# Norm factor applied behind PSUM, token tiles transposed on landing, a ring of ten raw and two high-part buffers

## The chip, the cores and the metric

The kernel runs on the 8 cores of one Trainium2 chip, the same program on each core with other data. The time is the device time of the slowest core, in microseconds (us). Five engines of a core work side by side: TensorE (PE; its weight loads are PEld), VectorE (DVE), ScalarE (ACT), GpSimd (POOL) and SyncE (SP), which issues most transfers. They meet at semaphores only.

## What is computed

One inference step of one layer of an encoder: RMSNorm, one wide projection, a gated depthwise convolution beside sparse attention chosen by an indexer, a gated merge, a SwiGLU, a last RMSNorm. All of it is float32. What the change touches is the first norm and the projection:

```python
def _rms_norm(x, g):
    y = xf * lax.rsqrt(jnp.mean(xf * xf, axis=-1, keepdims=True) + EPS)
    return (y * g.astype(jnp.float32)).astype(x.dtype)
...
    h = _rms_norm(x, g_mix)
    z = h @ w_in
    a, b, q, k, v, qi, ki, wi, ga, gb = jnp.split(z, SPLIT_POINTS, axis=-1)
    u = a * jax.nn.sigmoid(b)
    ki = _layer_norm(ki, idx_ln_g, idx_ln_b)
```

D_MODEL is 2048, there are 16 heads of 128, and the hidden width is 5632. A core owns 64 tokens (a chunk of the prompt, or the sample's tokens) and needs keys and values of 256 tokens.

## The kernel before

**Work units.** Every core reads all weights once, 298 MB with its other inputs. The weights are cut into 277 units of 128 x 2048 numbers, 1 MB each (the unit of ki has 640 KB), and `make_plan` lists their order. The names: qi, ki for the indexer; q, k, v; cb and ca for the convolution's gate and value; ga and gb for the two gates; ao, co, o for the output projections; gate, up, down for the channel mixer. Units 0 to 3 are qi, 4 is ki, 5 the first k unit, 8 the second. Up to unit 116 heavy and light units alternate: mostly one k or v unit and two light ones (26 v, 27 and 28 q, 29 k; 90 v, 93 k; 108 v, 109 and 110 gb, 111 v), and from 35 to 74 a pattern of five: cb or ca, ga, k or v, cb or ca, ga (37 k, 40 cb; 49 ga, 52 v; 57 v). From 117 on all units are light: co, ao, o, then the channel mixer.

**Raw slots.** `w_raw` is a ring of RING_RAW = 9 slots in SBUF. SP's `load_unit` issues unit n as soon as `units_used`, which TensorE raises after each unit, says that unit n - 9 is done (L452 to 454). Other transfers stand in SP's queue between the units (`queue`, `queue_used`).

**Parts.** Units of SPLIT (ki, k, v, cb, ca; 49 of them) are multiplied as high and low parts in three matmuls. ScalarE's `high` copies `w_raw` to `w_hi` (L830, a ring of RING_HI = 3), VectorE's `low` writes `w_raw - w_hi` in place of the raw data (L1010). TensorE waits for both (L590, L591). The main loops of the two engines put them AHEAD = 4 units ahead:

```python
for n in range(N):            # ScalarE          for n in range(N):          # VectorE
    high(n + AHEAD)                                  for name, arg in after[n]: ...
    for name, arg in after[n]: ...                   low(n + AHEAD)
```

**Steps.** `after[n]` lists what follows unit n on each engine, in the same order everywhere: evacuations (`k`, `v`, `q`, ...), transposes, index scores (`idx`), `top`, `scores`, `probs_T`, `pv`, `o_T`, `u_T` (behind which GpSimd convolves), and `ln_mean`, `ln_var`, `ln_norm`. An engine works strictly through its own list, so a step that waits holds up all behind it. `scores` of the first pair stands at unit 37, `ln_var` at unit 108. The k evacuation (L1180, L1182) and v evacuation (L1189, L1190 on VectorE, L921 on ScalarE) are such steps; `ki_T` and `kiT` make the indexer's keys.

**The start.** Two tiles of 128 tokens land (`x_in`). ScalarE sums squares (L840) and takes the root (L842); VectorE's `diagonal` refines 1/root and writes it on a diagonal; TensorE's `x_transposed` multiplies the token tile by that diagonal, which transposes and scales in one (L581), the second tile behind unit 0. VectorE multiplies by the gain (L1045) and splits into `h_hi` and `h_lo` (L1052) with ScalarE (L852).

Of the kernel before, what the change touches and what calls it, by code (L numbers as in the profile page):

```python
# [10 lines left out]
P = 128  # L11
CHUNK = 64
CORES = 8
RING_RAW, RING_HI = 9, 3
AHEAD = 4
K_BUFS = 5
# [5 lines left out]
XT_AFTER = 0  # L22
# [40 lines left out]
def build(nc, a, o):  # L63
# [6 lines left out]
    DI, HI = 64, 16  # L70
# [25 lines left out]

    def follow(unit, step, arg=0):
        after[unit].append((step, arg))
# [59 lines left out]
    for p in range(K_BUFS):  # L158
        queue(at["k", p, 0] - 1, "load_keys", p)
# [25 lines left out]
    for m in range(4):  # L185
        use(("x", m), [X_BANKS[m]], ("h_scaled", m + 1))
    for n in range(N):
# [27 lines left out]
        if n == XT_AFTER:  # L215
            for m in range(4, 8):
                use(("x", m), [X_BANKS[m - 4]], ("h_scaled", m + 1))
        for step, x in after[n]:
            if step == "ki_T":
# [37 lines left out]
    with ctx:  # L257
# [43 lines left out]
        key_bias = sb("key_bias_sb", [P, SK])  # L301
        eps = sb("eps", [P, 1])
        stat = sb("stat", [P, 2])
        std, var, rstd, tmp = sb("std", [P, 2]), sb("var", [P, 2]), sb("rstd", [P, 2]), sb("tmp", [P, 2])
        bn, mv = sb("bn", [P, 2, 6]), sb("mv", [P, 2, 2])
# [3 lines left out]
        ssq = sb("ssq", [P, 2])  # L309
        bias = sb("bias", [P, SK])  # L310
# [81 lines left out]
        x_squared, x_std, x_rstd, x_T = sem("x_squared"), sem("x_std"), sem("x_rstd"), sem("x_T")  # L392
# [56 lines left out]
        def _(sp):  # L449
# [43 lines left out]
            steps = {"load_keys": load_keys, "load_values": load_values, "store_k": store_k, "store_v": store_v,  # L493
# [70 lines left out]
        def _(pe):  # L564
# [109 lines left out]
            def transposed(item, j, out, src, done_sem, count=4):  # L674
# [3 lines left out]
                done.then_inc(done_sem, 1)  # L678

# [122 lines left out]
            def hidden(j):  # L802
# [3 lines left out]
            steps = {"ki_T": ki_T, "kiT": kiT_, "qi_T": qi_T, "q_T": q_T, "idx": idx, "score": score_, "u_T": u_T,  # L806
                     "ln_mean": ln_mean, "ln_var": ln_var, "scores": scores, "probs_T": probs_T, "pv": pv,
                     "o_T": o_T, "m": m_, "x1": x1_, "g_final": g_final_, "act": hidden}
            x_transposed(1)
            for n in range(N):  # L810
                unit(n)
                if n == XT_AFTER:
                    x_transposed(0)
# [6 lines left out]
        def _(sc):  # L820
            fn = nc.scalar.activation

            def high(n):
                if n not in split_no:
                    return
# [10 lines left out]
            for t in (1, 0):  # L836
# [4 lines left out]
                sc.wait_ge(x_squared, 2 - t)  # L841
# [538 lines left out]
```

## Time and profile before

| | us |
|---|---|
| median of 3 runs | 912.14 (911.81 to 912.23) |
| the profiled execution | 915.14 |
| span of its slowest core (3) | 913.4 |
| spans of the other cores | 904.5 to 913.3 |

| engine (core 3) | busy us | share |
|---|---|---|
| TensorE, matmuls | 726.1 | 79% |
| VectorE | 192.5 | 21% |
| ScalarE | 156.3 | 17% |
| GpSimd | 115.9 | 13% |
| transfers | 299.74 MB, 328 GB/s | 97% |

The profile is of one execution, on its slowest core. A busy share is a mean over stages that have different limits, so the windows by stage say more than the table. The chain of work that ended last is followed back from the end: at each piece it names what released the next. Where it changes from one engine to the transfers, the limit changes. "idle before" in a timeline's brackets is the engine's idle time ahead of that instruction, with what ended it.

### The profile page before, as it was taken

The page shows a single profiled execution, that of the slowest core. Times are in us where ns is not written, and L with a number is a line of the kernel's source. Part 1 is how long each engine was busy: PE and PEld are TensorE (multiplying, and loading weights), DVE is VectorE, ACT ScalarE, POOL GpSimd, SP SyncE. Part 2 cuts the span into 40 slices and gives each one's busy share as a digit, 9 for nine tenths or more (in the row PEclk, how much of TensorE's full clock was granted, in tenths as well). Part 3 has the DMA queues.
Part 4 walks back from the last instruction along what each step waited for, and adds up shares of the span by engine and source line. Part 5 has one row for each costly group of instructions (what it writes and reads, how often), then busy time and mean ns, then how long its engine had stood idle before and what let it go on. Part 6 is the DMA issues. An engine that isn't in the chain of part 4 may idle for free.

```text
span 913.4 us, 8678 instructions; the slowest of 8 cores (904.5 to 913.4 us)
## 1 busy us (share of the span) xinstructions
PE 726.1 (79%) x3649; PEld 357.9 (39%) x3649; DVE 192.5 (21%) x273; ACT 156.3 (17%) x177; POOL 115.9 (13%) x132
## 2 busy tenths in 40 slices
PE   4889999999999999999866566676576666656665
PEld 3665567666676566664212111121121111111311
DVE  3344654544543323230101000000000000000001
ACT  4222224553433222250001000000000000000001
POOL 0000000005999960000000000000000000000000
PEclk9999999999999999999999999999999999999999
DMA  8999999999999999989999999999999999999993
GB/s 277 318 340 331 331 335 339 328 331 343 340 325 346 325 342 311 338 293 317 331 344 345 322 344 345 344 332 343 342 347 327 348 335 345 332 342 346 340 336 127
DMA packets 47351, 299.74 MB, mean 328 GB/s; under 512 B 7473, under 2 KB 10033, under 8 KB 11857
## 3 DMA queue, kind: packets, MB, share of 16 engines
q1 hardware_dynamic: 46449, 298.62, 97.2%
q10 hardware_dynamic: 864, 0.58, 0.2%
q8 instruction: 29, 0.48, 0.2%
q14 instruction: 9, 0.07, 0.0%
HBM read 297.46 MB, written 1.71 MB: 328 GB/s over the span
## 4 chain that ended last, share of the span: by engine, by line
DMA 51%; PE 46%; SPq 1%; DVE 1%; issue 1%; ACT 0%; DVEq 0%
DMA w_raw<-in_w_gate 15%; DMA w_raw<-in_w_up 14%; PE A L642 11%; DMA w_raw<-in_w_down 9%; DMA w_raw<-in_w_k 4%; PE H L621 4%; PE H L610 3%; PE H L623 3%; PE H L622 3%; PE B L642 3%; PE H L611 3%; PE H L612 3%; DMA w_raw<-in_w_gate_last 3%; DMA w_raw<-in_w_o 3%; DMA w_raw<-in_w_down_last 3%; PE H L662 2%
## 5 line engine op out<-in xcount | busy, mean ns | idle before, releaser
L662 PE MATMUL H<-w_raw,h_own 128*64 128x512 f32 x640 | 157.9, 616 | 88.3 <-DMA w_raw<-in_w_up 44.4
L1010 DVE TENSOR_TENSOR w_lo<-w_raw,w_hi 128x2048 fp32r<-128x2048 f32 (+1 forms) x49 | 114.1, 2329 | 101.5 <-ACT w_hi L830 101.3
L662 PEld LDWEIGHTS H<-w_raw,h_own 128*64 128x64 f32 x640 | 39.7, 138 | 205.0 <-DMA w_raw<-in_w_up 80.0
L830 ACT ACTIVATE w_hi<-w_raw 128x2048 fp32r<-128x2048 f32 (+1 forms) x49 | 92.9, 1898 | 153.4 <-DMA w_raw<-in_w_k 74.3
L642 PE MATMUL B<-w_raw,act 128*64 128x512 f32 x320 | 77.3, 604 | 42.7 <-DMA w_raw<-in_w_down 42.7
L534 POOL TENSOR_TENSOR tap<-u_all,conv_w_sb 128x256 f32<-128x256 f32 x62 | 64.0, 1033 | 219.0 <-DVE u_all L1155 214.4
L642 PE MATMUL A<-w_raw,h_own 128*64 128x512 f32 x384 | 90.7, 602 | 0.0
L610 PE MATMUL H<-h_hi,w_hi 128*128 128x256 f32 x256 | 74.3, 290 | 3.1 <-issue 3.1
L1254 DVE SCALAR_TENSOR_TENSOR hid<-H,rstd,silu_t 128x512 f32<-128x512 f32 (+1 forms) x6 | 4.2, 706 | 334.8 <-PE H L662 291.9
L611 PE MATMUL H<-h_lo,w_hi 128*128 128x256 f32 x256 | 72.5, 283 | 0.0
L612 PE MATMUL H<-h_hi,w_lo 128*128 128x256 f32 x256 | 72.4, 283 | 0.0
L972 ACT ACTIVATE silu_t<-H,rstd 128x512 f32<-128x512 f32 (+1 forms) x6 | 3.9, 651 | 320.1 <-PE H L662 257.5
L642 PEld LDWEIGHTS B<-w_raw,act 128*64 128x64 f32 x320 | 19.5, 136 | 96.7 <-DMA w_raw<-in_w_down 72.6
L610 PEld LDWEIGHTS H<-h_hi,w_hi 128*128 128x128 f32 x256 | 48.9, 191 | 11.3 <-issue 10.5
L542 POOL TENSOR_TENSOR acc<-acc,tap 128x256 f32<-128x256 f32 x60 | 52.3, 872 | 0.3
L621 PE MATMUL H<-w_hi,h_hi 128*128 128x512 f32 x128 | 52.2, 408 | 0.0
L623 PE MATMUL H<-w_hi,h_lo 128*128 128x512 f32 x128 | 50.5, 395 | 0.0
L622 PE MATMUL H<-w_lo,h_hi 128*128 128x512 f32 x128 | 50.5, 395 | 0.0
L611 PEld LDWEIGHTS H<-h_lo,w_hi 128*128 128x128 f32 x256 | 49.0, 191 | 0.0
L612 PEld LDWEIGHTS H<-h_hi,w_lo 128*128 128x128 f32 x256 | 48.8, 191 | 0.0
L642 PE MATMUL A<-w_raw,m_own 128*64 128x512 f32 x128 | 32.0, 631 | 13.9 <-DMA w_raw<-in_w_o 13.9
L642 PEld LDWEIGHTS A<-w_raw,h_own 128*64 128x64 f32 x384 | 24.3, 136 | 45.3 <-issue 44.4
(210 smaller groups left out, 565.1 us busy)
## 6 DMA issues: line engine op xcount, KB each, us to landing
w_raw<-in_w_gate SPq DMA_DIRECT2D x40, 1024.0 KB, 26.3
w_raw<-in_w_up SPq DMA_DIRECT2D x40, 1024.0 KB, 26.2
w_raw<-in_w_down SPq DMA_DIRECT2D x40, 1024.0 KB, 26.0
w_raw<-in_w_k SPq DMA_DIRECT2D x16, 1024.0 KB, 14.3
w_raw<-in_w_q SPq DMA_DIRECT2D x16, 1024.0 KB, 17.4
w_raw<-in_w_v SPq DMA_DIRECT2D x16, 1024.0 KB, 12.3
w_raw<-in_w_ga SPq DMA_DIRECT2D x16, 1024.0 KB, 14.0
w_raw<-in_w_ao SPq DMA_DIRECT2D x16, 1024.0 KB, 13.0
```

Source lines behind the costliest of these rows:

```text
L534: g.tensor_tensor(tap[:, k % 2], window, along(conv_w[:, four, k:k + 1]), ALU.mult)\
L542: g.tensor_tensor(acc[:, four, :], acc[:, four, :] if k else along(CONV_B[:, four].unsqueeze(2)), tap[:, k % 2], ALU.add).then_inc(tap_add ...
L610: mm(out, hi[:, w], h_hi[:, k, :], start=k == 0, stop=False)
L611: mm(out, hi[:, w], h_lo[:, k, :], start=False, stop=False)
L612: done = mm(out, lo[:, w], h_hi[:, k, :], start=False, stop=k == KD - 1)
L621: mm(out[:], h_hi[:, k, tok], hi[:, w], start=first, stop=False)
L622: mm(out[:], h_hi[:, k, tok], lo[:, w], start=False, stop=False)
L623: done = mm(out[:], h_lo[:, k, tok], hi[:, w], start=False, stop=last)
L642: done = mm(out[j][halves[h], :], own, raw[:, quarter(2 * j + h)], start=start and name != "down", stop=stop and name != "down")
L662: done = mm(out[halves[h], :], own[:, 2 * u + kk, :], raw[:, quarter(2 * kk + h)], start=start and kk == 0, stop=stop and kk == 1)
L830: fn(w_hi[:, m % RING_HI, 0:width(n)], w_raw[:, n % RING_RAW, 0:width(n)], ACT.Copy).then_inc(hi_ready, 1)
L1010: v.tensor_tensor(w_lo[:, n % RING_RAW, 0:w], w_raw[:, n % RING_RAW, 0:w], w_hi[:, split_no[n] % RING_HI, 0:w].bitcast(f32), ALU.subtract) ...
```

## The change

- The factor 1/root of the first norm is no longer in h. Tokens are transposed with the identity as soon as they land, both tiles ahead of unit 0. Root and refinement come later (`squared(0)` and one Sqrt behind the fourth part of h, `diagonals` on VectorE behind the sixth). A new step `rstd`, behind unit 1, spreads the factor over partitions (`r_keys`) and to the own tokens (`r_own`). Every evacuation of a product of h then multiplies by it: as the scale operand on ScalarE (qi, q, ga, gb, cb, v), by `scalar_tensor_tensor` on VectorE (ca, v), by one more instruction in k, and by four more small ones in `ki_T`.
- RING_RAW goes from 9 to 10, RING_HI from 3 to 2.
- Parts go from AHEAD = 4 to 3, and on both engines behind all steps of that unit (`parts_after`); ScalarE's `high` stood ahead of them.
- `load_keys` moves behind the k unit that it stood ahead of. The conv_hist and conv_w loads go from ScalarE's queue to SP's, behind unit 14; the other small loads on ScalarE's queue go ahead of its first work.

```diff
-RING_RAW, RING_HI = 9, 3
-AHEAD = 4
+RING_RAW, RING_HI = 10, 2
+AHEAD = 3
...
+    parts_after = [[n for n in split_units if n - (AHEAD if n >= EARLY else AHEAD_EARLY) == m] for m in range(N)]
...
-        queue(at["k", p, 0] - 1, "load_keys", p)
+        queue(at["k", p, 0], "load_keys", p)
+    queue(at["k", 1, 1], "load_conv")
+    follow(1, "rstd")
...
             def x_transposed(t):
-                pe.wait_ge(x_rstd, 2 - t)
+                pe.wait_ge(x_in[t], 16)
...
-                        done = mm(bank[X_BANKS[b]][:, j * P:(j + 1) * P], x_tok[:, t, k * P:(k + 1) * P],
-                                  diag[:, t, :], start=True, stop=True)
+                        done = tr(bank[X_BANKS[b]][:, j * P:(j + 1) * P], x_tok[:, t, k * P:(k + 1) * P], ident[:])
...
+            def rstd_(_):
+                pe.wait_ge(x_rstd_ready, 3)
+                wait_free(("rstd", 0))
+                for t in range(2):
+                    mm(S[:, t * P:(t + 1) * P], ones[:], diag[:, t, :], start=True, stop=True)
+                mm(PT[:, 0:2], to_own[:], x_rstd[:], start=True, stop=True).then_inc(r_spread, 1)
...
-            x_transposed(1)
+            for t in (1, 0):
+                x_transposed(t)
             for n in range(N):
                 unit(n)
-                if n == XT_AFTER:
-                    x_transposed(0)
...
+                if m == 3:
+                    squared(0)
+                    sc.wait_ge(x_squared, 2)
+                    fn(std[:], stat[:], ACT.Sqrt, bias=eps[:], scale=1.0 / D).then_inc(x_std, 1)
...
-                fn(v_tok[T:P, 1, :], H[1][T:P, :], ACT.Copy).then_inc(v_own, 1)
+                fn(v_tok[T:P, 1, :], H[1][T:P, :], ACT.Copy, scale=x_rstd[T:P, 1:2]).then_inc(v_own, 1)
...
             for n in range(N):
-                high(n + AHEAD)
                 for name, arg in after[n]:
                     if name in steps:
                         steps[name](arg)
+                for m in parts_after[n]:
+                    high(m)
...
-                v.tensor_copy(kT[:, p % K_BUFS, h, OWN:SK], H[h][:, KEYS - T:KEYS]).then_inc(k_copied, 1)
+                if head == 0:
+                    dve.wait_ge(r_copied, 3)
+                v.tensor_tensor(kT[:, p % K_BUFS, h, OWN:SK], H[h][:, KEYS - T:KEYS], r_keys[:, KEYS - T:KEYS], ALU.mult)\
+                    .then_inc(k_copied, 1)
+                chained(v.tensor_tensor(prior[:], H[h][:, 0:KEYS - T], r_keys[:, 0:KEYS - T], ALU.mult))
                 old = kT[:, p % K_BUFS, h, ALONE:OWN]
-                v.tensor_tensor(old, H[h][:, 0:KEYS - T], old, ALU.add).then_inc(k_copied, 1)
+                v.tensor_tensor(old, prior[:], old, ALU.add).then_inc(k_copied, 1)
+                dve.wait_ge(k_copied, 4 * p + 2 * h + 2)
...
-                low(n + AHEAD)
+                for m in parts_after[n]:
+                    low(m)
```

## Rows read from the trace of the kernel before

**Rows 1.** Busy tenths in 40 equal slices of the span (page, part 2).
```profile
PE   4889999999999999999866566676576666656665
...
POOL 0000000005999960000000000000000000000000
...
DMA  8999999999999999989999999999999999999993
```

**Rows 2.** Windows: stretch; length, TensorE busy (instructions), granted clock, transfers' share, GB/s.
```profile
0.00:23.00 23.00, 10.68 (x69) 1.00 0.85 277
23.00:60.00 37.00, 29.89 (x199) 0.95 1.00 327
60.00:343.00 283.00, 283.00 (x1534) 1.00 1.00 335
343.00:385.00 42.00, 42.00 (x263) 1.00 0.98 325
385.00:427.00 42.00, 42.00 (x216) 1.00 0.92 302
427.00:890.00 463.00, 306.35 (x1331) 0.99 1.00 339
```

**Rows 3.** Chain that ended last: start us, length us, what.
```profile
426.62 16.09 DMA w_raw<-in_w_ao
```

**Rows 4.** Weight issues (L454): landing of that at 396.0; issue at 409.0 and landing.
```profile
DMA to landing us min/median/max: 4.8/4.8/4.8
...
409.01 2.04 SPq L454 DMA_DIRECT2D w_raw<-in_w_co  x2
...
DMA to landing us min/median/max: 8.2/8.2/8.2
```

**Rows 5.** Chain, TensorE around units 26, 40, 92, 111 (same columns as rows 3).
```profile
122.54 3.58 PE A L642 x16
...
162.65 0.23 PE B L621
...
336.46 0.80 PE PT L768 x12
...
401.31 0.43 PE H L621
...
407.10 3.58 PE B L642 x16
```

**Rows 6.** Timeline of ScalarE and VectorE, 122 to 133 us: start, length, what, [idle].
```profile
122.58 0.59 ACT L921 ACTIVATE v_tok<-H 64x512 f32<-64x512 f32 x1 [5.47 <-PE H L623]
...
132.03 0.23 DVE L1180 COPY kT<-H 128x64 f32<-128x64 f32 x1 [3.33 <-PE H L612]
132.18 0.35 DVE L1182 TENSOR_TENSOR kT<-H,kT 128x192 f32<-128x192 f32 x1
```

**Rows 7.** Timeline of ScalarE: the first exponential.
```profile
158.09 0.57 ACT L926 ACTIVATE scr<-scr,snmax 128x320 f32<-128x320 f32 x1 [4.51 <-DVE snmax L1200]
```

**Rows 8.** Timeline of VectorE: the subtraction behind unit 108's LayerNorm.
```profile
400.57 2.28 DVE L1010 TENSOR_TENSOR w_lo<-w_raw,w_hi 128x2048 fp32r<-128x2048 f32 x1
```

**Rows 9.** Line 1010 from 211 to 335 us: duration ns min/median/max.
```profile
L1010 DVE TENSOR_TENSOR w_lo<-w_raw,w_hi x18: 2280/2404/2808, 212.1 to 326.6; 128x2048 fp32r<-128x2048 f32 x18
```

**Rows 10.** Timeline of ScalarE, TensorE and VectorE around the first k units.
```profile
45.45 1.91 ACT L830 ACTIVATE w_hi<-w_raw 128x2048 fp32r<-128x2048 f32 x1 [8.74 <-DMA w_raw<-in_w_k]
...
47.68 0.36 PE L684 MATMUL B<-ident,kiw 80*128 80x80 f32 x2 [1.31 <-ACT kiw L856]
...
50.00 0.35 DVE L1069 BATCH_NORM_STATS2 bn<-B 128x6 f32<-128x64 f32 x2
...
53.08 0.44 PE L691 MATMUL B<-ident,ki_tok 128*128 128x128 f32 x2 [1.39 <-DVE ki_tok L1090]
```

**Rows 11.** Timeline of TensorE before unit 5, and the window 40 to 42 us.
```profile
39.13 0.55 PE L610 MATMUL H<-h_hi,w_hi 128*128 128x256 f32 x1 [3.07 <-issue]
...
40.00:42.00 2.00, 2.00 (x11) 2.00 (x11) 0.00 (x0) 0.00 (x0) 0.00 (x0) 0.50 0.99 348
```

More of the change, by code:

```diff
@@ L184, in build @@
     X_BANKS = ("B0", "B1", "H0", "H1")
-    for m in range(4):
-        use(("x", m), [X_BANKS[m]], ("h_scaled", m + 1))
+    for m in range(8):
+        use(("x", m), [X_BANKS[m % 4]], ("h_scaled", m + 1))
     for n in range(N):
@@ L214, in build @@
                 use((name, i), ["B0", "B1"], ("never", 0))
-        if n == XT_AFTER:
-            for m in range(4, 8):
-                use(("x", m), [X_BANKS[m - 4]], ("h_scaled", m + 1))
         for step, x in after[n]:
-            if step == "ki_T":
+            if step == "rstd":
+                use((step, x), ["S", "PT"], ("r_copied", 3))
+            elif step == "ki_T":
                 use((step, x), ["B1"], ("ki_read", 1))
@@ L309, in build @@
         ssq = sb("ssq", [P, 2])
+        to_own = sb("to_own", [P, P], offset=place[0])
         bias = sb("bias", [P, SK])
@@ L491, in load_late, with load_conv @@
                     sp.dma_start(g_rows[h * T:h * T + 1], a["g_final"][h:h + 1]).then_inc(final_in, 16)
-            steps = {"load_keys": load_keys, "load_values": load_values, "store_k": store_k, "store_v": store_v,
+            def load_conv(_):
+                sp.dma_start(hist[:], a["conv_hist"]).then_inc(conv_in, 16)
+                sp.dma_start(conv_w[:], a["conv_w"]).then_inc(conv_in, 16)
+            steps = {"load_conv": load_conv, "load_keys": load_keys, "load_values": load_values, "store_k": store_k, "store_v": store_v,
                      "store_ki": store_ki, "store_tail": store_tail, "load_late": load_late}
@@ L840, in _ @@
                 fn(junk[:], x_tok[:, t, :], ACT.Square, accum_out=stat[:, t:t + 1]).then_inc(x_squared, 1)
-                sc.wait_ge(x_squared, 2 - t)
-                fn(std[:, t:t + 1], stat[:, t:t + 1], ACT.Sqrt, bias=eps[:], scale=1.0 / D).then_inc(x_std, 1)
-            for dst, name, s in ((role[:], "role", bias_in), (kiT[:, 0:PAST], "cache_kiT", ki_in),
-                                 (hist[:], "conv_hist", conv_in), (conv_w[:], "conv_w", conv_in)):
-                sc.dma_start(dst, a[name]).then_inc(s, 16)
-            sc.dma_start(key_bias[:], a["key_bias"][0].partition_broadcast(P)).then_inc(bias_in, 16)
+            squared(1)
             for m in range(8):
@@ L870, in q @@
                 for j in range(2):
[L871 removed]
+                    fn(q_tm[:, j, :], A[j][:], ACT.Copy, scale=r_own[:]).then_inc(q_copied, 1)
             def gate_a(_):
@@ L1030, in _, with diagonals @@
                 v.tensor_tensor(fold[:, c * T:(c + 1) * T], ident[:, 0:T], ident[:, T:P], ALU.add).then_inc(folded, 1)
-            def diagonal(t):
-                one = slice(t, t + 1)
-                dve.wait_ge(x_std, 2 - t)
-                chained(v.tensor_scalar(var[:, one], stat[:, one], 1.0 / D, EPS, ALU.mult, ALU.add))
-                newton_column(rstd[:, one], std[:, one], var[:, one], tmp[:, one])
-                v.tensor_scalar(diag[:, t, :], ident[:], rstd[:, one], None, ALU.mult).then_inc(x_rstd, 1)
+            for h in range(2):
+                v.tensor_copy(to_own[:, h * T:(h + 1) * T], ident[:, P - T:P]).then_inc(x_rstd_ready, 1)
+            def diagonals():
+                dve.wait_ge(x_std, 1)
+                chained(v.tensor_scalar(var[:], stat[:], 1.0 / D, EPS, ALU.mult, ALU.add))
+                newton(x_rstd[:], std[:], var[:], tmp[:])
+                for t in range(2):
+                    done = v.tensor_scalar(diag[:, t, :], ident[:], x_rstd[:, t:t + 1], None, ALU.mult)
+                done.then_inc(x_rstd_ready, 1)
             def scaled(m):
@@ L1084, in ki_T @@
                 newton(rstd[:], std[:], var[:], tmp[:])
+                chained(v.tensor_tensor(rstd[:], rstd[:], x_rstd[:], ALU.mult))
                 for t in range(2):
```

66 lines of the change are left out of this document (39 added, 27 removed).

## The prediction

> **What bounds the kernel now.** I read the busy slices of the page first, then busy times by stage, then the chain. The slices show the transfers at 9 tenths nearly everywhere, and TensorE at 9 tenths only up to the 19th slice [rows 1]. The stages make it sharp [rows 2]. From 60 to 427 us TensorE has no gap (283.00 of 283.00, then twice 42.00 of 42.00). From 427 to 890 it works 306 of 463 us while the transfers are busy all the time at 339 GB/s. The transfers have holes in three places: the first 23 us (share 0.85), 343 to 385 (0.98) and 385 to 427 (0.92). The chain says the same: work of TensorE up to 426.62, from there a transfer, two microseconds of matmuls, the next transfer, to the end [rows 3].
>
> So the end is set by the last byte of the weights. After 427 us nothing can be won but bandwidth. What counts is how long the transfers stand still before that: 42 x 0.02 + 42 x 0.08 = 4.2 us in 343 to 427 [rows 2]. They stand still there because a transfer of a weight unit may only start when the unit nine places earlier has been used, and TensorE, without a gap, does not use them fast enough. The transfer issued at 396.0, when unit 108 was done, lands after 4.8 us, the least of all, so that nothing else can have been under way, while 8.2 us pass for that of unit 121 at 409.0 (issued as unit 112 is done, landed at 417.2) [rows 4]. That is the lever: each microsecond by which the issues around 390 to 410 us come earlier, or later, is a microsecond of the end, down to the 4.2 us that are there.
>
> **Part 1: ten raw slots.** Unit n is then issued when unit n-10 is done, not n-9. The last issue before the queue fills again is that of unit 121. Now it waits for unit 112, a light unit that ends at 409.0; with ten slots it waits for unit 111, which ends at 407.10 [rows 4, 5]. The issues before it move by 1.9 us (a light unit) or 5.8 us (a heavy one, as from 401.31 to 407.10) [rows 5]. If TensorE kept its times, unit 121 would land 407.1 + 4.8 = 411.9 instead of 417.2; that is more than the 4.2 us of holes, so the slot alone is worth those 4.2 us.
>
> **Part 2: parts later.** For each of the 49 split units ScalarE copies out a high part (1.91 us) and VectorE subtracts (2.29 us) before TensorE can start. Now the pair for unit n stands four units ahead, ScalarE's even ahead of that unit's steps. In the new kernel both stand behind all steps of unit n-3. On VectorE and ScalarE the steps queue up in front of them, so I walked all 49: the end of the steps of unit n-3, plus 1.91, plus 2.29, against TensorE's start of unit n. Most come in time. The plain case is a k unit, two light units, a split unit: 3.58 us from the end of the one to the start of the other, against the k unit's evacuation and 2.29. The evacuation was 0.5 us (two instructions, starts 0.15 apart, the second 0.35 long [rows 6]); now it becomes three, the third waiting for the second: 0.15 + 0.35 + 0.35 and two waits of 0.06, about 1.0 us. 3.3 against 3.58: in time by 0.3. Five come late before 385 us:
> - Unit 29: unit 26 ends v. ScalarE copies v_tok from 122.58 for 0.59, so high 123.2 to 125.1, low 127.4; TensorE starts at 122.54 + 3.58 = 126.12 [rows 5, 6]: 1.25 us late.
> - Unit 93, the same pattern, but 0.80 us of TensorE's work on PT lies between [rows 5]: 1.25 - 0.80 = 0.45.
> - Unit 40: behind the exponential of the first scores, which starts at 158.09 now and 0.35 later behind the longer evacuation; with 0.57 for itself it ends at 159.0, high 160.9, low 163.2; TensorE starts at 162.65 [rows 5, 7]: 0.55.
> - Unit 52: the same behind the exponential of unit 49, without a k evacuation in front: 0.3.
> - Unit 57: behind u_T's evacuation: 0.1.
>
> That is 2.65 us. Then comes unit 111, which is at the decisive place: its subtraction now stands behind the LayerNorm chain of unit 108. VectorE is through with it at 400.57, low would be ready 2.3 later, at 402.9, and TensorE starts at 401.31 [rows 5, 8]: 1.6 us. Together 4.25 us.
>
> GpSimd convolves in the 10th to the 15th slice [rows 1], about 211 to 335 us, and the subtraction has a median of 2404 ns there, against the 2.28 us elsewhere [rows 8, 9]. I charge 0.1 us, and only where less is left: at unit 57. (The Trainium skill, "GPSIMD Engine Reference", section "Specifications", has GpSimd's SBUF interfaces shared with VectorE, with contention for VectorE instructions with two SBUF inputs. By that rule, the trace agrees, each of the seven tight units of this stretch, 57 to 81, could meet a subtraction at the longest that the row shows.) The longest is 2808 ns [rows 9]; seven times about 0.25 past the margin is 1.8 us more, which goes into the upper end.
>
> **Part 3: the start.** Tokens are transposed when they land and not when their rstd is there. That looks like several microseconds, but landings cover it: ScalarE sat idle for 8.74 us until unit 8 landed at 45.45, and TensorE stood before unit 5 for the same reason [rows 10, 11]. What these need is bytes. The first cache keys (128 x 2 x 256 numbers, 256 KB) go behind the k unit, and conv_hist and conv_w (128 x 8 x 61 numbers, 244 KB) go out of its way; 0.5 MB at 327 GB/s [rows 2] is 1.6 us. Second gain: ScalarE waited for unit 8 and converted it before it copied kiw, and TensorE, done with unit 5 at 46.4, stood 1.31 us for kiw; it stood 1.39 more for ki_tok, up to unit 8 at 53.5 [rows 10]. With steps first that wait goes. What is late next is VectorE: evacuation 1.0 and the ki chain 3.1 us long (50.00 to 53.08 [rows 10]) plus four small instructions (0.75), and only then the subtraction for unit 8. With k unit 5 done 1.6 earlier, at 44.8: 44.8 + 1.0 + 3.8 + 2.3 = 51.9 against 53.5 now: about 1.5 us gained for TensorE, for good, since it has no gap behind this. Bounds: 0, if the byte order brings nothing, to 2.9.
>
> The upper one has a reason. Before unit 5 TensorE stood 3.07 us and was then granted 0.50 of its clock (1.2 of 2.4 GHz), so the unit took 39.1 to 46.4, 7.3 instead of 5.8 us [rows 5, 10, 11]. In the new kernel the gap there is some 2.2 us. (The Trainium skill, "TensorE: Matmul & The Clock Gate", section "The HAM clock gate": the rate follows how busy TensorE has been recently. By that rule the shorter gap may not cost the clock.) Whether it does changes the gain from 1.5 to 2.9 us.
>
> **The rest** costs nothing that sets the end. The rstd spread (three small matmuls; the 12 of a PT step take 0.80 [rows 5]) lies between unit 1 and 2, where TensorE waits for landings. The scale operands on ScalarE's copies replace copies without one. VectorE's evacuations of v and u do two operations in the instruction that did one; were each as much as 0.3 us longer, it would still lie under ScalarE's copy and high part. SP gets load_conv behind unit 14: two issues more, long before the convolution at 211. Stores move one place in a longer ring, which is the same moment.
>
> **The sum.** Lateness of TensorE at unit 111: 4.25 - 1.5 = 2.75 us. Unit 121 is issued at 407.1 + 2.7 = 409.8 and lands 4.8 later, 414.6 instead of 417.2. Gain 2.6 us. From there to the end the same bytes. The profiled execution took 915.14 us, its span 913.4; the median of the three runs is 912.14, 0.33% below it. 912.14 x (1 - 2.6 / 915.14) = 909.5.
>
> **The rivals.**
> - *The slot whole*: the parts are in time, as unit 5 runs at full clock and the walk was too careful; lateness under 1.2 us. All 4.2 us come: 907.9. For it: two of my five late units are under 0.4 us. Against: unit 111 alone is 1.6. Chance 0.15.
> - *The slot eaten*: lateness near 5.3 us; unit 121 lands when it did: 912. It needs 2.6 us more than I walked, as when the start brings nothing and the rows with GpSimd cost 1 us. The one slot is bought with one buffer of high parts and one unit of lead. That the change doesn't help where it was to (the norm's latency is under the landings anyway) ends here too. Chance 0.27.
> - *Slower: VectorE's evacuation of k sets TensorE*. Nine split units stand three behind a k unit with two light ones between and 0.3 us to spare. If the three dependent instructions take 1.7 us and not 1.0, each loses 0.4 to 0.5: 4 us; with GpSimd's 1.8 lateness is 8.5 us. From 5.3 us on it goes to the end in full: 912.1 + 3.2 = 915.3. Against: the rows of its two instructions are 0.23 and 0.35 us [rows 6]. Chance 0.15.
> - My forecast: 0.43.
>
> **How the numbers follow.** Cases that end below 910.3 (0.2% under 912.14, about what a measurement of this kernel tells from no change): the whole slot, and four fifths of my forecast: 0.50. Within 0.2%: the rest of it, and nearly all of the eaten slot: 0.34. Above 914.0: the third rival and the tail of the second: 0.16. Range: from the floor, 912.1 - 4.2 and 0.5 for landings at the start, 907.5, to near the third rival, 914.5. My forecast's own range is 908.5 to 911.
>
> **What would show it.** Right: the share of the transfers in 385 to 427 us rises from 0.92 to about 0.97; TensorE has gaps before units 29 and 111 of about 1.2 and 1.6 us, released by w_lo; unit 8 starts near 52; nothing changes after 430 us but by a shift. Wrong: no gap at all (first rival), a gap before most k and v units (third rival), or transfers that stand still elsewhere, as at the start.

## The result: slower by 4 us, and the profile after

The changed kernel takes 917.19 us (median of 10 runs, 915.21 at the lowest), the kernel before 912.55 beside it (median of 10). The ratio is 1.0046 with a 95% interval of 1.0035 to 1.0058; runs in which some cores had a lower granted clock are left out of it, and core spans with a mean granted clock under 0.975 out of the means further down. That is 4 to 5 us slower, where 2.6 us faster was forecast; it lies outside the range of 907.5 to 914.5. The profiled execution took 916.38 us with a span of 914.5 us on core 7, from which the rows below are.

The busy slices of TensorE and of the transfers, against [rows 1]: the dip of the transfers is at the 19th slice instead of the 18th. Tenths are too coarse for 4 us, so the stages follow.

```profile
PE   4889999999999999999966567576666666656665
...
DMA  8999999999999999998999999999999999999993
```

The busy times by stage, against [rows 2] (length; busy time and instructions of TensorE, its weight loads, VectorE, ScalarE, GpSimd; granted clock, share of the transfers, GB/s):

```profile
60.00:343.00 283.00, 278.03 (x1495) 180.03 (x1492) 130.07 (x152) 99.13 (x93) 115.62 (x124) 1.00 1.00 333
343.00:385.00 42.00, 42.00 (x281) 29.12 (x280) 14.33 (x25) 9.02 (x11) 0.00 (x0) 1.00 1.00 333
385.00:427.00 42.00, 40.30 (x200) 24.55 (x200) 11.52 (x15) 14.36 (x22) 0.00 (x0) 1.00 0.89 294
427.00:890.00 463.00, 304.64 (x1354) 85.96 (x1352) 16.32 (x30) 12.40 (x20) 0.00 (x0) 1.00 1.00 340
```

TensorE, which had no gap in 60 to 427 us, now stands for 5.0 us of the first stage and 1.7 of the third. The holes in the transfers from 385 to 427 us, which the tenth slot was to close, are wider: share 0.89 on core 7, where core 3 of the kernel before had 0.92 (means over the eight cores: 0.873 and 0.927). From 427 us on share and rate are those of the kernel before. What TensorE waited for in 60 to 427 us (engine and line, releaser: us in total, times, longest):

```profile
PE H L631 <- DVE w_lo L1029: 2.6, 3, 1.7
PE H L620 <- issue: 2.3, 2, 1.6
PE PT L687 <- DVE u_tok L1182: 0.9, 2, 0.5
PE B L631 <- DVE w_lo L1029: 0.6, 1, 0.6
```

These are subtractions that came late, and evacuations behind late subtractions. ("issue" at L620 is such a one as well: unit 29.) Its timeline (start, length, what, idle before and releaser) and, in a second fence, the chain that ended last around unit 111:

```profile
121.06 0.68 ACT L941 ACTIVATE v_tok<-H,x_rstd 64x512 f32<-64x512 f32 x1 [14.33 <-PE H L633]
...
121.76 1.91 ACT L845 ACTIVATE w_hi<-w_raw 128x2048 fp32r<-128x2048 f32 x1
...
123.78 2.29 DVE L1029 TENSOR_TENSOR w_lo<-w_raw,w_hi 128x2048 fp32r<-128x2048 f32 x1 [0.45 <-ACT w_hi L845]
...
126.17 0.35 PE L620 MATMUL H<-h_hi,w_hi 128*128 128x256 f32 x1 [1.57 <-issue]
```

```profile
401.54 0.32 ACT c_std L928
401.89 0.24 DVE c_var L1202
...
403.74 0.69 DVE acc L1205
404.44 2.21 DVE w_lo L1029
...
406.79 0.47 PE H L631
```

At both places it is the walk of the prediction: v_tok's copy, then the high part, then the low one; and the LayerNorm chain with the subtraction behind it.

For all units I use one quantity below. **Lateness** at a unit is the time at which TensorE is done with it in the profiled execution, less the same on the same core in the kernel before, as a mean over the cores. It comes from one execution of each kernel, and the cores differ: at unit 111 the 95% interval of the mean over the cores is some 1 to 3 us to either side. The changed kernel's:

```
unit        5     8    28    29    40    52    57    75    93   105   111   144   240
lateness  -2.5  -0.1  -0.2   1.4   1.8   2.4   3.5   4.5   5.1   4.9   6.6   3.5   3.8
```

TensorE is done with unit 111 6.6 ± 1.3 us late; 2.75 were forecast. Unit 240, near the end, is 3.8 us late.

### The profile page after: what moved, and what is told of

Read it like the earlier page. It is cut to its first block, busy times and chain, and to the rows that moved or that the text cites. A ratio compares the mean times of both kernels' runs of the same rounds, so it can differ in the third digit from the quotient of the medians.

```text
span 914.5 us, 8663 instructions; the slowest of 8 cores (906.1 to 914.5 us)
## 1 busy us (share of the span) xinstructions
PE 718.2 (79%) x3623; PEld 352.1 (38%) x3623; DVE 201.5 (22%) x292; ACT 156.3 (17%) x176; POOL 116.5 (13%) x132
## 4 chain that ended last, share of the span: by engine, by line
DMA 50%; PE 44%; DVE 2%; issue 2%; ACT 2%; SPq 0%; DVEq 0%; ACTq 0%
DMA w_raw<-in_w_down 13%; DMA w_raw<-in_w_gate 13%; DMA w_raw<-in_w_up 13%; PE A L652 10%; DMA w_raw<-in_w_o 5%; PE H L620 4%; PE H L631 4%; PE H L621 3%; PE H L622 3%; PE H L633 3%; PE H L632 3%; PE B L652 3%; DMA w_raw<-in_w_down_last 3%; DMA w_raw<-in_w_ki 3%; PE H L672 2%
## 5 line engine op out<-in xcount | busy, mean ns | idle before, releaser
L672 PE MATMUL H<-w_raw,h_own 128*64 128x512 f32 x640 | 155.0, 605 | 93.0 <-DMA w_raw<-in_w_up 50.2
L545 POOL TENSOR_TENSOR tap<-u_all,conv_w_sb 128x256 f32<-128x256 f32 x62 | 60.0, 969 | 219.8 <-DVE u_all L1189 214.9
L620 PE MATMUL H<-h_hi,w_hi 128*128 128x256 f32 x256 | 73.7, 288 | 4.1 <-issue 4.1
L553 POOL TENSOR_TENSOR acc<-acc,tap 128x256 f32<-128x256 f32 x60 | 56.8, 947 | 0.3
L620 PEld LDWEIGHTS H<-h_hi,w_hi 128*128 128x128 f32 x256 | 48.9, 191 | 12.4 <-issue 11.5
```

Source lines behind the costliest of these rows:

```text
L545: g.tensor_tensor(tap[:, k % 2], window, along(conv_w[:, four, k:k + 1]), ALU.mult)\
L553: g.tensor_tensor(acc[:, four, :], acc[:, four, :] if k else along(CONV_B[:, four].unsqueeze(2)), tap[:, k % 2], ALU.add).then_inc(tap_add ...
L620: mm(out, hi[:, w], h_hi[:, k, :], start=k == 0, stop=False)
L672: done = mm(out[halves[h], :], own[:, 2 * u + kk, :], raw[:, quarter(2 * kk + h)], start=start and kk == 0, stop=stop and kk == 1)
```

## Experiments

The runs were made on four chips, called A to D. The **span difference** compares with the kernel before on the same chip: the mean span of a core less its mean span in the kernel before, averaged over the cores, over all executions (35 to 96 core spans of each kernel tried, with a 95% interval). On chip A cores 2 and 3 are left out everywhere, and no ratio of times stands there. Lateness is over the cores at or above 0.975, too, but it always compares with the one trace of the kernel before, whatever the chip. It has two cores in e9_after and, as only one core of e2_norm reaches 0.975, four of that run at 0.964 to 0.978.

| kernel | chip | lateness at 111 | span difference, us | ratio of times |
|---|---|---|---|---|
| ring alone (e1_parts) | A | 6.9 | +1.8 ± 0.9 | |
| norm alone (e2_norm) | A | 2.0 | +0.9 ± 1.0 | |
| lead 4 (e3_lead4) | A | 5.1 | +0.8 ± 0.9 | |
| nine slots (e4_nine) | A | 8.6 | +7.1 ± 1.0 | |
| mixed leads (e5_mix) | B | 3.8 | -0.3 ± 0.6 | 0.9986 [0.9972, 0.9999] |
| unit 8 early (e6_early8) | B | 4.3 | -0.4 ± 0.6 | 1.0003 [0.9989, 1.0018] |
| both edits (e7_both) | B | 1.1 | -1.1 ± 0.6 | 0.9967 [0.9940, 0.9995] |
| kept busy (e8_warm) | B | 6.0 | 0.0 ± 0.7 | 0.9994 [0.9960, 1.0028] |
| changed kernel (e9_after) | C | 7.4 | +3.8 ± 0.7 | 1.0053 [1.0033, 1.0073] |
| both edits (e10_again) | C | -0.6 | -2.5 ± 0.6 | 0.9984 [0.9974, 0.9995] |
| both, 5.8 us wasted (e11_waste) | C | 5.7 | +2.5 ± 0.6 | 1.0033 [1.0020, 1.0046] |
| both, nine slots (e12_nine) | C | -0.9 | -0.3 ± 0.6 | 0.9993 [0.9983, 1.0004] |
| both, 3 us wasted (e13_waste3) | D | 2.8 | -0.1 ± 0.6 | 1.0001 [0.9989, 1.0012] |
| ring done well, norm of before (e14_ring) | D | 2.1 | -1.8 ± 0.6 | 0.9987 [0.9973, 1.0001] |
| both edits (e15_third) | D | -0.6 | -3.1 ± 0.7 | 0.9974 [0.9962, 0.9986] |

**Which half of the change: the ring or the norm.** The kernel before, with the ring's half:

```diff
-RING_RAW, RING_HI = 9, 3
-AHEAD = 4
+RING_RAW, RING_HI = 10, 2
+AHEAD = 3
...
-                high(n + AHEAD)
                 for name, arg in after[n]:
                     if name in steps:
                         steps[name](arg)
+                high(n + AHEAD)
```

> The kernel before with the ring's part of the change alone: ten raw slots, two high-part buffers, both parts of unit n behind all steps of unit n-3. Norm and start stay as before. Theory A (the late parts make the loss): TensorE is 5 to 6 us late at unit 111 (the k evacuation is shorter than in the changed kernel by 0.35 us), gaps before units 29, 93 and 111 again, and the time is 914.5 to 917 against 912.5 of before, half of the lateness having been taken off by the tenth slot. Rival B (the norm behind PSUM, with its longer evacuations and its chain of small VectorE steps, makes the loss): no lateness beyond 3 us, time 908.5 to 911.

And the changed kernel with the ring of before (nine and three buffers, lead 4, ScalarE's part in front of the steps):

> The changed kernel with the ring as before: nine raw slots, three high-part buffers, parts four units ahead, ScalarE's in front of the steps. The norm behind PSUM, the transposes at landing and the moved loads stay. Theory A: no gap of TensorE between 60 and 427 us, the time 910.5 to 912.5 (the start brings 0 to 2 us). Rival B: gaps before the split units behind k units remain, time 914 to 917.

The ring alone gives the lateness of the whole change, 6.9 us for 6.6, with gaps before the same units, and the same first row of TensorE's waits:

```profile
PE H L621 <- DVE w_lo L1010: 2.6, 3, 1.7
```

Its time is 1.8 us above the kernel before, just under the 2 to 4.5 us that I expected. Without the ring's half TensorE does not wait for a subtraction, and the kernel is 0.9 ± 1.0 us slower, where I had expected 0 to 2 us faster (core 4, 60 to 343 us; 343 to 427 as well):

```profile
60.00:343.00 283.00, 283.00 (x1536) 184.53 (x1536) 131.58 (x155) 99.55 (x93) 115.20 (x124) 1.00 1.00 334
```

Its lateness of 2.0 us is -1.1 and -0.5 on cores 4 and 5, and 5.0 and 4.4 on cores 0 and 1, where it grows with no wait for a subtraction; the mean granted clock of these four is 0.96 to 0.98. So the ring's half alone brings the lateness, and the norm's half isn't needed for it. How the loss of time divides is less sharp: 1.8 ± 0.9 and 0.9 ± 1.0 us on chip A, where the whole change was not run, against 3.8 ± 0.7 for it on chip C.

**Is it the lead, or the second buffer?** One number of the changed kernel: `AHEAD = 4`.

> The changed kernel with one number changed: parts four units ahead from unit 15 on instead of three; ten raw slots and two high-part buffers stay. Theory A: the gaps before units 29, 93 and 111 shrink from about 1.6, 0.6 and 1.7 us to under 0.5 each, lateness at unit 111 falls from 6.6 us to under 2.5, and the time is 908 to 911. If the second high-part buffer is what counts, and not the lead, gaps stay (ScalarE then waits for the split unit two before) and the time is 914 to 917. Rival B: 915 to 917.

The gaps before 29, 93 and 111 went. Others came: 2.0 us at unit 65 (0.2 in the changed kernel), 1.3 at 75 (0.5). The timeline of VectorE and TensorE there:

```profile
241.05 2.50 DVE L1029 TENSOR_TENSOR w_lo<-w_raw,w_hi 128x2048 fp32r<-128x2048 f32 x1 [5.02 <-ACT w_hi L845]
...
243.48 0.74 DVE L1228 SCALAR_TENSOR_TENSOR v_tok<-H,x_rstd,cv 128x512 f32<-128x512 f32 x1
...
245.09 0.66 PE L786 MATMUL PT<-v_tok,pT 128*64 128x128 f32 x8 [1.42 <-issue]
```

Unit 65's high part needs the buffer of unit 62, the second split unit before it, which ends at 239.02. VectorE stands at the subtraction for it from then to 243.5, with v's evacuation queued behind, and TensorE waits for v_tok. So both count. A lead of four pays in this kernel where the second split unit before is six back; in 35 to 75, where it is three back, the wait moves to what is queued behind it. I had expected 1.5 to 4.5 us below the kernel before and got 0.8 above: missed by this mechanism.

**What the slot is worth.** The changed kernel with `RING_RAW, RING_HI = 9, 2`:

> The changed kernel with nine raw slots instead of ten, all else as it is. Theory A: TensorE's lateness at unit 111 stays at 6 to 7 us, but each issue waits for one unit more, so the holes in the transfers between 343 and 427 us grow by the slot's worth, 3 to 4.5 us: time 920 to 922. If the slot bought nothing (the transfers stood still for another reason), the time is 917, as with ten.

Lateness is 8.6 us, not 6 to 7, and the time 7.1 us above the kernel before, just under the 7.5 to 9.5 that I expected. No kernel with this one difference ran on chip A, so the slot's worth is an estimate. The run is 5.3 us above the ring alone on the same chip and 1.7 us later at unit 111; with a microsecond of the end for each of lateness the slot is worth 3.6 ± 1.3 us while the parts are late. Against the changed kernel, across chips A and C, it is 7.1 - 3.8 = 3.3 us.

**Removing lateness at opposite ends.** Mixed leads, then unit 8 early, then both:

```diff
-parts_after = [[n for n in split_units if n - (AHEAD if n >= EARLY else AHEAD_EARLY) == m] for m in range(N)]
+LEAD = {n: 4 if n == 8 or 15 <= n < 35 or n > 75 else 3 for n in split_units}
+parts_after = [[n for n in split_units if n - LEAD[n] == m] for m in range(N)]
...
-    follow(ki + 3, "kiT")
-    queue_used(ki + 3, "store_ki")
+    follow(ki + 4, "kiT")
+    queue_used(ki + 4, "store_ki")
```

(Both edits; mixed leads alone is without "n == 8" and the lines on kiT, unit 8 early alone with 4 for unit 8 only.)

> The changed kernel with parts four units ahead for the split units 17 to 32 and from 78 on, where the split unit two before is at least six units back, and three ahead for the rest (35 to 75). Theory: the gaps before 29, 93 and 111 (1.6, 0.7 and 1.7 us, 4.0 together) go, those before 40, 52, 55, 57, 70 and 75 stay (3.4 together), lateness at unit 111 is 2.6 us instead of 6.6. With about a microsecond of the end per microsecond of lateness that is 3.5 to 5 us below the changed kernel and 0.5 to 2 below the kernel before. Rival: with two high-part buffers ScalarE has no room for a lead of four, as at units 65 and 75 of the kernel with lead four throughout: new gaps, no better than that kernel (0.8 us above the kernel before on undisturbed cores).

> The changed kernel with unit 8's parts one unit earlier (behind unit 4's steps, so that on VectorE they stand in front of the k evacuation and the ki chain), and with the transpose of the indexer's keys one unit later, behind unit 8. Theory: unit 8 starts near 48.5 us instead of 50.5 and at full clock, since TensorE stands only about 1.5 us before it: it ends near 54 instead of 57.8. Nothing else changes, the gaps from 29 to 111 stay: lateness at unit 111 is 2.6 to 3.2 us, and the time is that of the kernel with mixed leads within 1 us. That two kernels which remove lateness at opposite ends of the path get the same time is the test that lateness at unit 111 alone decides. Rival: something else in the middle of the kernel sets the end, and this one is no faster than the changed kernel.

> Both of the edits: mixed leads, and unit 8's parts early with the transpose behind it. Theory: lateness at unit 111 is -1.5 to -0.8 us, the queue of transfers is full through 343 to 427 us, and the end reaches its floor, the 4.2 us of holes of the kernel before: 3.5 to 4.5 us below the kernel before, and a further 1.5 to 2.5 below either edit alone. If the floor isn't there (the holes had another cause), the time is at most 1 us below either edit alone.

The two single edits leave 3.8 and 4.3 us of lateness, more than the 2.6 to 3.2 that I expected, and end within 0.1 us of each other. The first has lost exactly the gaps at 29, 93 and 111 and keeps 0.8 at 40, 0.6 at 52, 0.5 at 55, 0.6 at 57, 0.3 at 70 and 0.5 at 75. The second starts unit 8 at 48.4 us on core 4 and ends it at 54.4, at full clock. That equality was to show that lateness at unit 111 decides, however it is removed. It doesn't show it, as neither has holes left (mixed leads, core 4, 385 to 427 us):

```profile
385.00:427.00 42.00, 41.72 (x206) 24.05 (x204) 10.43 (x15) 13.90 (x21) 0.00 (x0) 1.00 1.00 329
```

As a mean over the cores the share is 0.999 with mixed leads, 0.995 with unit 8 early and 0.997 with both. Both together gain 1.1 us on chip B and not 3.5 to 4.5, and are 0.8 ± 0.6 below either edit alone: by my own words before the run, the outcome in which the floor isn't there. On chip B the cores of the kernel before have a mean span of 918.3 us, not 907 to 909, and the transfers reach 335 to 337 GB/s behind 427 us, not 339 to 341. That less is lost in holes when less can flow fits these numbers, but it is argued: no trace of the kernel before was kept on chip B, and the single edits ran on no other chip.

**The clock before unit 8.** In the changed kernel TensorE started unit 8 on core 7 at 50.48 us, 0.9 earlier than the same core did before. Its gaps ahead of that, and the windows:

```profile
48.23 0.44 PE L709 MATMUL B<-ident,ki_tok 128*128 128x128 f32 x2 [1.17 <-DVE ki_tok L1123]
50.48 0.55 PE L620 MATMUL H<-h_hi,w_hi 128*128 128x256 f32 x1 [1.81 <-issue]
```

```profile
46.00:48.00 2.00, 1.06 (x6) 0.14 (x2) 1.72 (x10) 1.56 (x1) 0.00 (x0) 1.00 0.95 324
48.00:50.00 2.00, 0.44 (x2) 0.20 (x2) 2.00 (x2) 0.00 (x0) 0.00 (x0) 1.00 0.98 345
50.00:52.00 2.00, 1.52 (x7) 1.55 (x8) 1.60 (x5) 0.00 (x0) 0.00 (x0) 0.59 0.96 341
52.00:54.00 2.00, 2.00 (x12) 2.00 (x12) 0.00 (x0) 1.11 (x1) 0.00 (x0) 0.56 1.07 392
```

TensorE had worked for 1.5 us of 46 to 50, and then had a granted clock of 0.59 and 0.56, most of these 4 us at the lower level, 1.2 of 2.4 GHz. The unit took 7.3 us instead of 5.8 or 5.9, on core 7 as on six others; on core 1 it kept the clock and took 5.9. To see whether the standing was the cause I filled it:

```diff
             def kiT_(_):
+                pe.wait_ge(r_copied, 3)
+                for _ in range(4):
+                    mm(PT[:], h_hi[:, 0, 0:P], h_hi[:, 0:2, :], start=True, stop=True)
                 pe.wait_ge(ki_done, 1)
...
                 done.then_inc(kiT_done, 1)
+                for _ in range(7):
+                    mm(PT[:], h_hi[:, 0, 0:P], h_hi[:, 0:2, :], start=True, stop=True)
```

> The changed kernel with eleven extra matmuls of 512 columns into a free bank where TensorE would stand still before unit 8: four after unit 7, seven after the transpose of the indexer's keys. They compute nothing that is used. Theory: the clock drop of unit 8 (0.59 and 0.56 granted at 50 to 54 us, 7.3 us for the unit) comes of TensorE standing still for some 3 us before it; kept busy it takes 5.8 us, lateness at unit 111 falls from 6.6 to 5.1 us and the time by 1.2 to 2 us against the changed kernel. Rival: the clock falls all the same (it follows something else than TensorE's own work); then unit 8 takes 7.3 us or more and the time stays.

```profile
50.00:52.00 2.00, 1.96 (x11) 0.99 (x8) 1.83 (x8) 1.01 (x1) 0.00 (x0) 1.00 1.01 354
52.00:54.00 2.00, 1.81 (x10) 1.19 (x8) 2.00 (x2) 0.00 (x0) 0.00 (x0) 1.00 1.03 354
```

The granted clock stays at 1.00 and unit 8 takes 5.85 us (53.93 to 59.78 on core 4), and 5.8 or 5.9 on every other core. Lateness fell less than expected, to 6.0, since the landings at the start are later on chip B (unit 5 ends 0.7 us later). What it does to the time can't be read, as the changed kernel itself did not run on this chip.

**How lateness becomes time.** If lateness at unit 111 decides, TensorE may be made late in any way. In the kernel with both edits I put matmuls that compute nothing used in front of unit 105, and beside it ran the changed kernel, both edits without waste, and both edits with nine slots:

```diff
                 start, stop = u == 0, u == cnt - 1
+                if n == 105:
+                    for _ in range(27):
+                        mm(H[0][:], h_hi[:, 0, 0:P], h_hi[:, 0:2, :], start=True, stop=True)
```

> The changed kernel as it is, on the same chip as the next three, so that all four share one bandwidth. Lateness at unit 111 is 6.6 us again. Where the transfers reach 339 GB/s it is 3 to 4 us above the kernel before; where they are slower (330 GB/s, as on the chip of the last four runs), the queue is more often full and it is 0 to 2 us above.

> The kernel with both edits (mixed leads, unit 8 early) once more, beside the changed kernel on one chip. No holes in the transfers from 343 to 427 us (share 1.00). It is 3 to 5 us below the changed kernel, and below the kernel before: by 3 to 4 us at 339 GB/s, by about 1 at 330.

> The kernel with both edits, and 27 matmuls of 512 columns in front of unit 105 that compute nothing used (about 5.8 us of TensorE). All parts are in time as in the kernel without them; TensorE is simply later by 5.8 us from 383 us on, so lateness at unit 111 is that of the changed kernel, 6.6 us. Theory (lateness of TensorE at unit 111 decides, however it came about): holes come back at 385 to 430 us, and the time is that of the changed kernel within 0.7 us. Rival (the late parts hurt in another way too, as by stalls of the queue in the stretch before): this kernel stays 2 us or more below the changed one.

> The kernel with both edits, with nine raw slots instead of ten. Lateness at unit 111 stays 1 to 2 us; holes of 3 to 5 us come back at 343 to 427 us. With the slot worth its 4 us also where the parts are in time, it is 3 to 4.5 us above the one with ten at 339 GB/s (1 to 2 at 330).

The stage 385 to 427 us of both edits, then with waste, then with nine slots:

```profile
385.00:427.00 42.00, 41.72 (x212) 23.88 (x210) 9.60 (x15) 13.90 (x21) 0.00 (x0) 1.00 0.99 322
```

```profile
385.00:427.00 42.00, 41.72 (x207) 25.94 (x207) 9.31 (x14) 13.54 (x21) 0.00 (x0) 1.00 0.84 280
```

```profile
385.00:427.00 42.00, 41.72 (x216) 24.04 (x212) 9.61 (x15) 13.90 (x21) 0.00 (x0) 1.00 0.94 304
```

Waste alone, with the parts as in the kernel without it, brings the holes back (0.84 here, 0.812 as a mean of the cores) and moves the end by 5.0 us, of the 6.3 that lie between the changed kernel and both edits (more than the 3 to 5 that I expected of the latter; the 2.5 below the kernel before is less than the expected 3 to 4). So the ring's late parts do harm by making TensorE late. The remaining 1.3 ± 0.9 is more than the 0.7 that I had allowed. The shares don't account for it: the changed kernel has the larger holes in 343 to 385 us (0.984 against 1.002, 0.7 us), but the kernel with waste has those in 385 to 427 (0.812 against 0.873, 2.6 us). It was also 0.9 us less late than the 6.6 of the changed kernel, and may owe most of the 1.3 to that. This stays open.

With nine slots the end is 2.2 ± 0.9 us later, not 3 to 4.5, and this is the one test of the slot by one edit on one chip. Only 0.055 x 42 = 2.3 us of holes are left in 385 to 427 (share 0.945 as a mean of the cores), and a slot can't give more than the holes.

The last question was the tie, which I had put at 5.3 us of lateness. 14 matmuls instead of 27:

> The kernel with both edits, and 14 matmuls in front of unit 105 that compute nothing used (3.0 us), so that lateness at unit 111 is about 2.5 us, what my prediction gave the changed kernel (2.75). The prediction's own step would make it 2.4 to 2.6 us faster than the kernel before, as unit 121 is then issued earlier than before and the tie is at 5.3. The other reading: unit 121 isn't the last issue that decides; the ones of 122 to 124 do too, and unit 124 waits for unit 114 with ten slots and for 115 with nine, a light unit of 1.9 us between. Then the tie is where lateness eats those 1.9 us, less what the queue still holds: between the kernel without waste (2.5 us below before at lateness -0.4) and the one with 5.8 us of it (2.5 above at 6.0), 2.9 by a straight line, and this kernel is within 0.7 us of the kernel before.

> The kernel before, its norm and start untouched, with ten raw slots, two high-part buffers, mixed leads and unit 8 early with the transpose behind it: the ring's part done well, without the norm's part. The first k unit stays behind the slow clock there, so unit 8 ends near 55.7 us and not at 54; lateness at unit 111 is about 1.4 us, and the time 0.5 to 1.5 us below the kernel before and about 1 above the kernel with both edits. If the norm behind PSUM is worth nothing, the two are equal; if it costs in the middle (its longer k evacuations), this one is lower.

> The kernel with both edits again, as the measure for the other two on the same chip: 1.5 to 3 us below the kernel before where the transfers reach 339 GB/s behind 427 us, about 1 where they are slower.

```profile
385.00:427.00 42.00, 41.72 (x207) 23.84 (x208) 9.61 (x15) 13.90 (x21) 0.00 (x0) 1.00 0.88 307
```

At 2.8 us of lateness the kernel is where the kernel before is, -0.1 ± 0.6. The tie is near 3 us. Against the same kernel without waste the end moves by 3.0 us for 3.4 us of lateness, and by 5.0 for 6.3 on chip C: 0.8 to 0.9 per microsecond. Lateness at unit 111 alone does not give every end, though. The ring done well is 2.1 us late (1.4 expected) and gains 1.8 us (0.5 to 1.5 expected), about 1 us more than this rate would give it, and the ring alone lost less for its 6.9 us than the changed kernel for its 6.6.

The ring done well without the norm's half gains 1.3 ± 0.9 less than both edits. The norm's half (the transposes at landing and the moved loads, which were not tried apart) is worth about that, once unit 8 is no longer held up behind the ki chain; in the change as it was made it was worth nothing at the end of unit 8 (lateness -0.1, and 0.1 with the ring alone).

Both edits together are faster than the kernel before on all three chips (ratios 0.9967, 0.9984 and 0.9974; median on chip D 909.31 us), and by 6.3 us than the changed kernel on chip C. Gaps of 0.3 to 0.8 us before units 40 to 75 are still in them.

## Why the prediction was wrong, step by step

**What bounds the kernel: right, on the chip of the forecast.** Behind 427 us the share is 1.00 and lateness only shifts, from 3.5 at unit 144 to 3.8 at 240. The issues around 390 to 420 us are the lever; waste put there, and nothing else, moved the end by 5 us.

**Part 1, the size of the holes: too large.** I took 4.2 us from core 3 [rows 2]. As a mean over the eight cores the shares are 0.995 and 0.927, which is 3.3 us. The kernel with both edits, with a share of 0.995 and 0.969 there on chips C and D, gained 2.5 and 3.1.

**Part 1, "unit 121 lands 4.8 us after its issue": the step that failed.** From it came the tie at 5.3 us, the gain of 2.6 and the border of the third rival. In the changed kernel it holds (SyncE's issues on core 7, the first at 412.64 for unit 121, the one at 422.02 for unit 124, and the time from each of the two to its landing):

```profile
412.64 9.71 SPq L461 DMA_DIRECT2D w_raw<-in_w_co  x4
```

```profile
DMA to landing us min/median/max: 4.8/4.8/4.8
```

```profile
422.02 0.33 SPq L461 DMA_DIRECT2D w_raw<-in_w_co  x1
```

```profile
DMA to landing us min/median/max: 6.8/6.8/6.8
```

There unit 120 has landed, at 412.60, when unit 121 is issued. At the lateness that I forecast it has not (both edits with 3 us wasted, core 2: the issue of unit 121 and its time to landing; unit 120 landed at 413.2):

```profile
410.52 0.33 SPq L462 DMA_DIRECT2D w_raw<-in_w_co  x1
```

```profile
DMA to landing us min/median/max: 6.9/6.9/6.9
```

Means over the cores, us:

```
                       lateness  121 issued  landed   124 issued  landed
kernel before              0        408.4     416.6      417.8     426.5
both edits, 3 us wasted    2.8      409.3     415.8      419.0     426.2
changed kernel             6.6      413.1     418.6      422.5     430.0
```

My 409.8 for the issue was right (409.3). But the transfer took 6.5 us, as unit 120's was still under way, and it landed 0.8 us earlier than in the kernel before, not 2.6. Units 122 to 124 are then issued one by one as units 112 to 114 end, 1.2 us later than before for unit 124, and of the 0.8 us 0.3 are left. So the tie is near 3 us, not 5.3: with the forecast's own lateness of 2.75 there would have been no gain at all. The landing of unit 124 follows the end well: against the kernel before it is 3.5 us later in the changed kernel, 2.2 later with 5.8 us wasted, 0.3 earlier with 3 us wasted and 2.8 earlier with both edits on chip D, for span differences of 3.8, 2.5, -0.1 and -3.1. With both edits on chip C it does so less, -1.1 for -2.5. A time from issue to landing belongs to what is under way at that moment; I had carried the shortest one of [rows 4] to a moment with other transfers beside it, and had not walked on to where the queue is full.

**Part 2, the late units: the second step that failed.** All six places that I walked were late, but three more were, and the sum was too small. Against my walk, from the lateness between neighbouring units:

```
unit       29    40    52    55    57    70    75    93   111
walked   1.25   0.55  0.3    -    0.1    -     -    0.45  1.6
measured  1.6   0.8   0.6   0.5   0.6   0.4   0.5   0.7   1.7
```

4.25 us became 7.4 (0.3 come back at unit 36). Units 29 and 111 agree within 0.4. Each of the walked ones is 0.1 to 0.5 above, as the walk left out the hand-overs between engines (0.04 to 0.1 each in the timeline of unit 29) and took v_tok's copy at 0.59, not 0.68. Units 52 and 57 lie behind ScalarE's steps, and 57 and 75 in GpSimd's stretch, where the subtraction has a median of 2458 ns against 2292 before it:

```profile
L1029 DVE TENSOR_TENSOR w_lo<-w_raw,w_hi x18: 2292/2458/2859, 211.8 to 320.5; 128x2048 fp32r<-128x2048 f32 x18
```

[rows 9] had shown much the same, 2404 ns, and the upper end of the range had 1.8 us for it. The Trainium skill ("GPSIMD Engine Reference", section "Specifications") has GpSimd share its SBUF interfaces with VectorE, with contention for instructions with two SBUF inputs; this trace agrees, as the subtraction has two and takes longer there.

The one at 55 I had not seen, though the rule for it is plain: a wait holds up what is queued behind it.

```profile
209.83 1.92 ACT L845 ACTIVATE w_hi<-w_raw 128x2048 fp32r<-128x2048 f32 x1 [5.72 <-PE H L633]
211.78 2.29 DVE L1029 TENSOR_TENSOR w_lo<-w_raw,w_hi 128x2048 fp32r<-128x2048 f32 x1 [5.76 <-ACT w_hi L845]
...
213.99 0.75 DVE L1182 SCALAR_TENSOR_TENSOR u_tok<-B,x_rstd,sig_b 128x512 f32<-128x512 f32 x1
...
214.79 0.66 PE L687 MATMUL PT<-ident,u_tok 128*128 128x128 f32 x4 [0.40 <-DVE u_tok L1182]
```

Unit 53 ends at 212.54, and its evacuation could start. It stands behind the subtraction for unit 55, itself 1.9 us late for the high part, and TensorE waits 0.40 us at the transposes of u. My walk looked only at the parts, against the start of their own unit.

**Part 3, the start: the gain came and went.** Before unit 5 the clock did what the upper bound hoped for. The kernel before had its lower level there on six of eight cores, and unit 5 took 7.1 us as a mean; in the changed kernel it took 5.8 on all eight (core 7, against the 0.50 of [rows 11]):

```profile
40.00:42.00 2.00, 2.00 (x19) 2.00 (x18) 0.00 (x0) 0.00 (x0) 0.00 (x0) 1.00 0.99 307
```

Unit 5 was done 2.5 us earlier. From there to the start of unit 8 my walk took 1.0 + 3.8 + 2.3 = 7.1 us, and 7.2 were measured. Unit 8 started at 51.0 us as a mean over the cores, 1.3 earlier than before (52.4); I had forecast 51.9 and a gain of 1.5, counted from core 3's 53.5. The clock then took the gain back, as unit 8 needed 7.2 us for 5.9. I had looked at TensorE's standing before unit 5 only, and the gaps before unit 8 lost the clock there. In the kernel before, two gaps of 1.3 and 1.4 us [rows 10] have the light units 6 and 7 between them; in the changed kernel gaps of 1.2 and 1.8 us have 0.44 us of transposes between them. The Trainium skill ("TensorE: Matmul & The Clock Gate", section "The HAM clock gate") ties the rate to how busy TensorE was of late; the run kept busy agrees, at 1.00 for 0.59. I had used that rule for the gap that the change shortens, not for the ones it leaves before unit 8. Lateness at the end of unit 8 was -0.1 and not -1.5: 1.4 of the 3.9 us by which the forecast for unit 111 was short.

**The rivals.** The evacuation of k was no rival: its three instructions start at 43.30, 43.45 and 43.83, and take 0.9 us, as I had 1.0. No gap before most k units. "The slot eaten" is what happened, and more: both terms, lateness (6.6 for 2.75) and the tie (3 for 5.3), were off in the same direction, and either of them alone would have taken the forecast gain. Unit 121 landed 2.0 us later than before, where "the slot eaten" had it land when it did.

## What to carry to other kernels

The tenth slot was worth the holes that it could close and no more, and on the chip with slower transfers there were hardly any with ten slots even at 4 us of lateness. Walk all issues of the tight stretch, each with the unit it waits for and with what is under way beside it, until the queue is full again, and don't take the fastest landing for all. When a step is put later in an engine's program, walk also what then stands behind it, and add the hand-overs: many small margins of 0.1 to 0.3 us were all lost here. The lead set unit by unit, as far as the buffer of the split unit two before allowed, left less lateness here (3.8 us) than three (6.6) or four (5.1) throughout. And compare a core with itself: core 7 after against core 3 before makes unit 8 start 2.8 us earlier, each core against itself 1.3 as a mean.

## What was not expected of the hardware

Two short gaps cost the clock: 1.2 and 1.8 us of standing with 0.44 us of work between them, and unit 8 lost 1.5 us on core 7; with eleven matmuls without use in them (0.23 us each, by the 6.3 us of the 27) it lost nothing. A busy share of 1.00 is not one bandwidth: behind 427 us it was 335 to 337 GB/s on chip B, 339 to 341 on chips C and D, and on chip C the kernel without holes moved 327 GB/s at a share of 0.995 in 385 to 427 us (mean of the cores), less than the 340 behind 427. The Trainium skill ("HBM Reference", section "Specifications") says that two cores share one domain's bandwidth; a hole of one core may then serve its neighbour, by which closing all of them would give less than their sum. No run here tells that apart.
